# Attention's result computed transposed, with v held in TensorE and probabilities divided ahead of their transposes

## What was changed

Before, `attend` held a head's transposed probabilities and moved 64 columns of v through them; the result had tokens on partitions, VectorE divided it by the sums of the probabilities while taking it from PSUM, and TensorE transposed it. Now VectorE divides the probabilities themselves, ahead of their transposes. `attend` holds 64 columns of v and moves 128 columns of probabilities, so the result comes out transposed, two heads one above the other in 128 partitions of a bank; VectorE copies it straight to `attnT`.

```diff
--- before.py
+++ after.py
@@ -97,7 +97,6 @@
         hT = scratch(0, 0, KD * T).rearrange("p (k t) -> p k t", k=KD)
         kn = scratch(1, 0, TT * DA).rearrange("p (a n) -> p a n", a=TT)
         qn = scratch(1, 1024, TT * DA).rearrange("p (a n) -> p a n", a=TT)
-        attn = kn
         attnT = scratch(1, 1024, KA * T).rearrange("p (k t) -> p k t", k=KA)
         qT = scratch(2, 0, KA * T).rearrange("p (k t) -> p k t", k=KA)
         kT = scratch(2, 1024, KA * T).rearrange("p (k t) -> p k t", k=KA)
@@ -181,7 +180,7 @@
 
         names = """gain_in consts inv_ok ident_ok vec_row_ok vec_ps vec_ok x_rms x_norm xT_ps hT_dve hT_act
             idx_ps iw_ps idx_sb iw_sb k_ps q_ps kq_sq kq_ss kq_rms kq_norm dots_ps relu_ok mask_ok v_ps v_sb kT_ps kT_sb qT_ps qT_sb logit_ps masked negmax prob_ok uT_ps uT_sb
-            gate_ps gate_sb probT_ps probT_sb attn_ps attn_ok attnT_ps attnT_sb diff_ok
+            gate_ps gate_sb prob_share probT_ps probT_sb attn_ps attnT_sb diff_ok
             pooled_ps pooled_sb branch_ps merge_ok mergedT_ps mergedT_sb out_ps x1_ok x1_rms
             x1T_ps x1T_act x1T_dve rw_ok logits2_ps rt_top rt_exp rt_ok weight_ok logits2_read weightT_ps weightT_sb first_pick place_ps
             place_ok most_ok result_dve result_act stored bias_ok""".split()
@@ -833,19 +832,20 @@
                 dve.wait_ge(s["masked"], H * (tt + 1))
                 nc.vector.tensor_scalar(neg_max[:, tt, :], max_l[:, tt, :], -1.0, None, ALU.mult).then_inc(s["negmax"], 1)
 
+            for tt in range(TT):
+                keys = slice(KEY_AT[tt], KEY_AT[tt] + KEYS[tt])
+                dve.wait_ge(s["prob_ok"], H * (tt + 1))
+                chain.link(nc.vector.reciprocal(den[:, tt, :], den[:, tt, :]))
+                inv = den[:, tt, :].rearrange("p (h a) -> p h a", a=1).to_broadcast([P, H, KEYS[tt]])
+                nc.vector.tensor_tensor(probs[:, :, keys], probs[:, :, keys], inv, ALU.mult).then_inc(s["prob_share"], 1)
+
             dve.wait_ge(small_in, 16 * 7)
             gain = vecs[:, V_G2:V_G2 + KD].rearrange("p (k a) -> p k a", a=1).to_broadcast([P, KD, E])
             nc.vector.tensor_tensor(rw[:, :, :], rw[:, :, :], gain, ALU.mult).then_inc(s["rw_ok"], 1)
 
             for tt in range(TT):
-                dve.wait_ge(s["prob_ok"], H * (tt + 1))
-                chain.link(nc.vector.reciprocal(den[:, tt, :], den[:, tt, :]))
                 dve.wait_ge(s["attn_ps"], tt + 1)
-                inv = den[:, tt, :].rearrange("p (h a) -> p h a", a=1).to_broadcast([P, H, HD])
-                nc.vector.tensor_tensor(heads(attn[:, tt, :]), heads(bank[tt][:, :]), inv, ALU.mult).then_inc(s["attn_ok"], 1)
-            for tt in range(TT):
-                dve.wait_ge(s["attnT_ps"], tt + 1)
-                nc.vector.tensor_copy(attnT[:, :, tt * P:(tt + 1) * P], bank[6 + tt][:, :].rearrange("p (k t) -> p k t", k=KA)).then_inc(s["attnT_sb"], 1)
+                nc.vector.tensor_copy(attnT[:, :, tt * P:(tt + 1) * P], bank[tt][:, :].rearrange("p (k t) -> p k t", k=KA)).then_inc(s["attnT_sb"], 1)
 
             dve.wait_ge(s["gate_sb"], 4 * TT)
             for j in range(2 * TT):
@@ -1113,25 +1113,26 @@
                 mm.then_inc(s["probT_ps"], 1)
 
             def attend(tt):
-                for h in range(H):
+                for j in range(KA):
                     for kb in range(tt + 1):
-                        at = PROB_AT[(tt, h, kb)]
-                        mm = pe.matmul(bank[tt][:, h * HD:(h + 1) * HD], probsT[:, at:at + P], v[:, kb, h * HD:(h + 1) * HD],
-                                       start=(kb == 0), stop=(kb == tt))
+                        for h in (2 * j, 2 * j + 1):
+                            at = PROB_AT[(tt, h, kb)]
+                            mm = pe.matmul(bank[tt][HD * (h % 2):HD * (h % 2 + 1), j * P:(j + 1) * P], v[:, kb, h * HD:(h + 1) * HD],
+                                           probsT[:, at:at + P], start=(kb == 0), stop=(kb == tt), skip_group_check=True)
                 mm.then_inc(s["attn_ps"], 1)
 
             pe.wait_ge(s["masked"], 2 * H)
             gate(0, 0)
             gate(0, 1)
             pe.wait_ge(s["uT_sb"], 2)
-            pe.wait_ge(s["prob_ok"], H)
+            pe.wait_ge(s["prob_share"], 1)
             transpose_probs(0)
             transpose_probs(1)
             gate(1, 0)
             pe.wait_ge(s["probT_sb"], 2)
             attend(0)
             gate(1, 1)
-            pe.wait_ge(s["prob_ok"], 2 * H)
+            pe.wait_ge(s["prob_share"], 2)
             transpose_probs(2)
             transpose_probs(3)
             gate(2, 0)
@@ -1142,11 +1143,7 @@
             pe.wait_ge(s["probT_sb"], 6)
             attend(1)
             gate(3, 0)
-            for tt in range(TT):
-                pe.wait_ge(s["attn_ok"], tt + 1)
-                for j in range(KA):
-                    mm = pe.transpose(bank[6 + tt][:, j * P:(j + 1) * P], attn[:, tt, j * P:(j + 1) * P], ident[:, :])
-                mm.then_inc(s["attnT_ps"], 1)
+            pe.wait_ge(s["attnT_sb"], TT)
             pe.wait_ge(small_in, 16 * 7)
             pe.wait_ge(s["diff_ok"], G)
             for g in range(G):
```

## The computation

```python
logits = jnp.einsum('bthd,btkhd->bhtk', qb, ksel) * scale
p = jax.nn.softmax(jnp.where(valid[:, None], logits, -jnp.inf), axis=-1)
y_attn = jnp.einsum('bhtk,btkhd->bthd', p, vsel)
...
merged = sig(g_attn) * (y_attn @ w_branch_attn) + sig(g_pool) * (y_pool @ w_branch_pool)
x = x + merged @ w_out
x = x + moe(rmsnorm(x))          # top 4 of 32 experts, 12.6 MB of weights each
```

## Baseline

| | |
|---|---|
| time, median of 3 runs | 1143.26 us (1141.15 to 1143.31) |
| time of the profiled execution | 1138.21 us |
| span of the profiled execution | 1136.5 us |
| TensorE busy | 1084.6 us (95%) |
| VectorE, ScalarE, GpSimd busy | 196.1, 140.1, 14.9 us |
| read from HBM | 431.14 MB |

### Profiler output for the unedited kernel

The page is one execution under the profiler, slowest core; times in us unless marked ns, Lnnn a source line. Parts: engine busy times, 40 slices in busy tenths (PEclk is TensorE's granted clock), DMA queues, the critical chain, the costliest instruction groups (busy, mean ns, idle before and its releaser), DMA issues.

```text
span 1136.5 us, 11852 instructions
## 1 busy us (share of the span) xinstructions
PE 1084.6 (95%) x4926; PEld 424.7 (37%) x4926; DVE 196.1 (17%) x503; ACT 140.1 (12%) x287; POOL 14.9 (1%) x34
## 2 busy tenths in 40 slices
PE   7999999999999999999999999999999999999997
PEld 5474544633333333333333333333333333333332
DVE  1630011312211111111111111111111111111101
ACT  2114111201100011010000000000000000000001
POOL 0004000000000000000000000000000000000000
PEclk9999999999999999999999999999999999999998
DMA  9824526799999999999999999999999999999995
GB/s 348 319 107 148 217 78 252 285 414 431 426 428 427 428 429 426 430 428 429 428 428 428 429 428 428 429 427 430 428 429 428 427 430 428 429 428 430 428 424 206
DMA packets 42069, 432.49 MB, mean 381 GB/s; under 512 B 4268, under 2 KB 5824, under 8 KB 17344
## 3 DMA queue, kind: packets, MB, share of 16 engines
q1 hardware_dynamic: 40416, 431.26, 90.6%
q10 hardware_dynamic: 1632, 0.95, 0.3%
HBM read 431.14 MB, written 1.05 MB: 380 GB/s over the span
## 4 chain that ended last, share of the span: by engine, by line
PE 64%; DMA 34%; DVE 0%; issue 0%; ACT 0%; SPq 0%; DVEq 0%; ACTq 0%
DMA ring<-in_expert_w_dram 34%; PE bank L330 23%; PE bank L345 12%; PE bank L1036 9%; PE bank L354 4%; PE bank L1192 2%; PE bank L1172 2%; PE bank L320 2%; PE bank L291 2%; PE bank L336 1%; PE bank L1097 1%; PE bank L307 1%; PE bank L312 1%; PE bank L1026 1%; PE bank L1119 0%
## 5 line engine op out<-in xcount | busy, mean ns | idle before, releaser
L330 PE MATMUL bank<-ring,work 128*64 128x512 f32 x2048 | 450.3, 594 | 16.3 <-DMA ring<-in_expert_w_dram 16.2
L330 PEld LDWEIGHTS bank<-ring,work 128*64 128x64 f32 x2048 | 142.7, 137 | 321.6 <-issue 280.5
L345 PE MATMUL bank<-ring,work 128*64 128x512 f32 x1024 | 230.7, 597 | 17.3 <-DMA ring<-in_expert_w_dram 16.8
L345 PEld LDWEIGHTS bank<-ring,work 128*64 128x64 f32 x1024 | 73.0, 137 | 168.6 <-issue 134.3
L925 DVE TENSOR_SCALAR work<-bank 128x512 f32<-128x512 f32 x31 | 21.4, 692 | 458.0 <-PE bank L330 458.0
L1036 PE MATMUL bank<-ring 128*128 128x512 f32 x224 | 98.5, 594 | 0.0
L698 ACT ACTIVATE work<-work 128x512 f32<-128x512 f32 x31 | 19.5, 630 | 495.7 <-DVE work L925 495.7
L354 PE MATMUL bank<-work,putT 64*128 64x512 f32 x256 | 63.6, 615 | 1.4 <-ACT work L714 1.4
L376 DVE TENSOR_TENSOR work<-bank,vecs 128x512 f32<-128x512 f32 x32 | 22.1, 692 | 227.8 <-PE bank L307 226.7
L1036 PEld LDWEIGHTS bank<-ring 128*128 128x128 f32 x224 | 41.8, 190 | 48.4 <-issue 48.2
L291 PE MATMUL bank<-xn,pick 128*64 128x512 f32 x248 | 58.5, 592 | 0.0
(11 more groups left out here) (185 smaller groups left out, 448.2 us busy)
## 6 DMA issues: line engine op xcount, KB each, us to landing
ring<-in_expert_w_dram SPq DMA_DIRECT2D x190, 2048.0 KB, 41.9
ring<-in_w_in_dram SPq DMA_DIRECT2D x8, 2048.0 KB, 19.2
ring<-in_w_out_dram SPq DMA_DIRECT2D x2, 2048.0 KB, 7.8
ring<-in_expert_w_dram SPq DMA_DIRECT2D x3, 1024.0 KB, 42.9
ring<-in_w_branch_attn_dram SPq DMA_DIRECT2D x1, 2048.0 KB, 8.4
ring<-in_w_branch_pool_dram SPq DMA_DIRECT2D x1, 2048.0 KB, 7.8
ring<-in_w_in_dram SPq DMA_DIRECT2D x1, 1296.0 KB, 7.5
xs<-in_x_dram SPq DMA_DIRECT2D x2, 512.0 KB, 4.0
```

What stands on the lines that cost most here:

```text
L330: mm = pe.matmul(dst, hTe[:, at:at + SLOTS], w[:, col:col + BANK], start=(k == 0 and not bias_first), stop=(k == KD - 1 and bias_first), s ...
L345: mm = pe.matmul(ps_out[SLOTS * half:SLOTS * (half + 1), :], actT_e[:, at:at + SLOTS], w[:, col:col + BANK], start=(k == 0), stop=(k == KD ...
```

## On the chip

About level: a run takes 0.43% less time than it did.

| | before | after |
|---|---|---|
| time, medians of 7 runs each | 1141.49 us (1139.06 to 1143.31) | 1134.98 us (1134.36 to 1137.06) |
| time of the profiled execution | 1138.21 us | 1134.36 us |
| its span | 1136.5 us | 1132.6 us |
| TensorE, VectorE busy | 1084.6, 196.1 us | 1081.5, 199.6 us |

The ratio of after to before is 0.9957, with a 95% interval of 0.9943 to 0.9970: faster by 3.4 to 6.5 us. Both intervals hold a gain of about 4 us.

The account below looks back on a forecast made before the run. TensorE was taken to set the pace where the change acts, and the expert weight stream the end. Savings of 0.87 and 2.6 us, 3.5 in all, took 1143.26 to about 1139.8 us, range 1137.4 to 1142.4.

Parts of the forecast that it names:

- The products with v would overlap by pairs of heads, at 0.054 us an instruction instead of 0.11, and gain 2.6 us: In attention's products with v on TensorE: 48 instructions in alternating halves take 2.6 us instead of 5.25.
- The transposes of the result go, 0.87 us: On TensorE after attention: eight transposes of the attention result are removed, saving 0.87 us.
- The divisions on VectorE stay off the path: On VectorE before the probabilities' transposes: added divisions finish near 97.2 us, before even the first transposes begin at 98.7.
- The forecast of 2.8 us for the larger one: On VectorE: dividing 2048 elements per partition takes 2.8 us, judged by 0.69 us for 512 elements.
- What TensorE saves ahead of the experts moves the end one for one: TensorE's saving before 222 us moves the whole expert weight stream and the end by the same amount.
- The time itself, 1139.8 us with a range from 1137.4: Whole kernel: 1143.26 us becomes 1139.8, between 1137.4 and 1142.4; faster 0.64, same 0.31, slower 0.05.
- The sum, 3.5 us: Total TensorE saving: 0.87 us from removed transposes plus 2.6 us from overlapping products with v.

## Review

### Why the direction was right and the time was missed

The main cause: TensorE needs 2.9 us less ahead of the experts (2.33 for the products, 0.87 for the transposes, less 0.28 for the gates behind them), and the weight stream that sets the end starts and ends earlier with it. Shown by giving it back: with 2.95 us of transposes that nobody reads added to the changed kernel, its ratio to the kernel before was 1.0003 (0.9992 to 1.0015).

- *The products with v would overlap by pairs of heads, at 0.054 us an instruction instead of 0.11, and gain 2.6 us.* The mechanism was right, the term somewhat too large. The two calls took 1.02 us for 16 instructions and 1.90 us for 32, so 16 more cost 0.88 us, 0.055 each; the rest, about 0.14 us a call, is paid at entry, and another 0.14 us appears in the gate projection behind it (7.06 instead of 6.92 us). The prediction had counted 48 instructions at the steady rate and nothing for the switch of shape; the net gain was 2.33 - 0.28 = 2.05 us. That two heads overlap is shown by the order of the products: with all even heads ahead of all odd ones they took 4.77 us instead of 2.92, 0.109 us for each further instruction instead of 0.055.

  The Trainium skill's page "TensorEngine Tiling (Array Packing)" says under "Tiling Modes", Key Properties, that a change of tiling mode drains TensorE. The trace agrees: the loads of 128x64 began 0.76 us after the last load of the gate, where loads of 128x128 had followed at 0.24 us. Under "Overview", Theoretical Speedup, the page gives up to twice the rate for a dimension of 64 or less; here the products went from 5.25 to 2.92 us, 1.8 times.

- *The transposes of the result go, 0.87 us.* Right: the pooling products follow the gate projection directly, and the last copy to `attnT` ends at 132.6 us, before they begin at 138.96.

- *The divisions on VectorE stay off the path.* Right: they took 1.86 and 2.87 us and ended at 92.20 and 97.15, 6.5 and 17.4 us ahead of the transposes that read them (98.68 and 114.51). With the division alone moved ahead the time was 0.9994 (0.9985 to 1.0004) of the kernel before. The forecast of 2.8 us for the larger one, from a 512-column eviction, was close. The smaller took longer per element, 1.8 ns against 1.4; nothing waited for it.

- *What TensorE saves ahead of the experts moves the end one for one.* Right within what can be measured. In the pair of traces TensorE reached the experts 3.15 us earlier (0.22 of it not from the change) and the end came 3.9 us earlier; 0.74 us arose inside the stream, whose transfer issued at 568.85 us landed in 39.28 us instead of 40.02. A second trace of the changed kernel showed 39.74 us and the kernel before with the delay 39.49, so these 0.74 us aren't a fixed gift of the change. The delay of 2.95 us added to the kernel before cost 2.7 to 6.4 us. Over all seven traces, edited kernels included, the first up projection starts anywhere from 218.68 to 224.51 us, and the end follows it by 913.6 to 914.9 us each time.

- *The time itself, 1139.8 us with a range from 1137.4.* This step failed: 1134.98 us lies below the range. The sum, 3.5 us, had been taken from 1143.26 us, a median of three executions, and that base was too high: the kernel before measured 1141.49 us with seven executions (these three among them), 1139.39 with 29 and, on another chip, 1139.86 with 15. Its profiled execution, 1138.21 us, stood on the page all along, 5 us under that median. From 1139.4 to 1139.9 us, a saving of 3.5 us makes 1135.9 to 1136.4, beside the changed kernel's 1134.98 and 1135.75. So most of the miss of 4.8 us is the base, 3.4 to 3.9 us, and the rest, 0.9 to 1.4 us, the size of the gain. By the seven executions of each kernel alone, 1.8 us would be the base and 3.0 the size. Why the three came out high isn't shown; a lower clock in them is possible (last section).

Open: whether the gain is TensorE's 2.9 us or 1 to 2 us more. Two direct comparisons gave 3.4 to 6.5 and 2.6 to 5.2 us, and the kernel with the saving given back was at most 0.9 us (0.9992 of 1139.4) better than the kernel before. That kernel's one traced execution was 2 us late ahead of its edit, so its time may count for too much. Single executions scatter by more than that.

### What to carry to other kernels

For a product with a 64-wide operand, try holding that operand and moving the 128-wide one, with neighbours in different halves of the array: here 0.109 us an instruction became 0.055, with the order of the two halves worth 1.85 us over the 48, at a price of about 0.28 us for each change to this shape and back. If that also yields the layout the next step wants, its transposes go too, and a division by row sums can move to where VectorE is idle. For a change of 0.3% take the level of a kernel from all executions at hand, the profiled one included, and let the range hold their whole spread: the sum by rows, 3.5 us, was 0.6 us from what TensorE saved; the base was 3.4 to 3.9 us too high.

### What the runs showed of the hardware beyond that

TensorE's granted clock (the share of full speed that it is allowed) fell by half in two of the seven traced executions at the same place ahead of the experts: where TensorE waits twice for VectorE's routing (0.42 and 0.57 us) just ahead of the first up projection. Windows of the changed kernel with all even heads ahead of all odd ones, that is without overlap (length, busy time of PE, PEld, DVE, ACT, POOL, then clock, DMA share, GB/s), and the chain there:

```profile
215.00:220.00 5.00, 4.00 (x27) 2.97 (x27) 3.07 (x16) 2.14 (x5) 0.00 (x0) 0.86 1.00 428
220.00:225.00 5.00, 5.00 (x13) 1.88 (x14) 2.35 (x9) 0.00 (x0) 0.00 (x0) 0.50 0.79 334
```

```profile
217.81 3.06 PE bank L299 x16
220.87 1.81 PE bank L1224 x2
222.68 15.26 PE bank L329 x64
```

A clock of 0.50 is 1.2 GHz instead of 2.4. At full clock these three pieces took 2.10, 0.91 and 13.88 us in the changed kernel, so TensorE lost 3.24 us here. The kernel before with only the division moved ahead lost 3.2 us at the same place (3.34, 1.81 and 14.95 us), while the kernel before, with the same two waits, kept a clock of 1.00 in its trace. So one trace can be 2 us late at the first up projection, and 3 us late behind it, for a reason that no edit made.

The other five traces kept a clock of 1.00 there and fell to half clock later, in the last expert's down projection, after TensorE had waited 2.31 and 0.29 us for VectorE. The chain there in the kernel before, and then in the kernel without overlap, whose clock stayed at 1.00 after the same waits:

```profile
1119.98 8.71 PE bank L345 x32
```

```profile
1121.60 7.04 PE bank L344 x32
```

The five took 8.61 to 8.74 us for this piece and the two 7.04, so these two lost 1.6 to 1.7 us less there, after the 3.2 us ahead of it. What decides where the clock falls isn't shown.

The mean granted clock of a whole execution is known for the untraced ones as well, and goes in part with their times. Of 44 executions of the kernel before, the six with a mean clock of 0.994 to 0.996 took 1141.5 to 1143.5 us, the other 38 (0.997 to 0.999) 1137.4 to 1141.5. The changed kernel's 17 executions all had 0.997 or 0.998. Beside the 13 executions of the kernel before at 0.997 on the same chip, ten of them gain 4.0 us (1139.71 and 1135.75).

It also bears on two of the edited kernels. Without overlap, six of twelve executions had 0.999 or 1.000 and took 1135.3 to 1137.3 us; the other six (0.996 and 0.997) took 1137.7 to 1140.6, with a median of 1138.56. Those six are 0.8 us under the kernel before at 1139.39, near the 1.07 us that this kernel saves on TensorE; all twelve are 1.9 under it. In the kernel before with 27 transposes added, the four executions at 0.997 have a median of 1142.14 us, 2.75 more than 1139.39, for a delay of 2.95. No run set the clock, so this is a reading and not a test.

The divisions held up GpSimd, which prepares the pooling at that time. Its timeline in the changed kernel:

```profile
91.20 1.06 POOL L539 TENSOR_TENSOR work<-work,inv_count 128x4 f32<-128x4 f32 x1
...
95.07 2.13 POOL L539 TENSOR_TENSOR work<-xn,inv_count 128x8 f32<-128x8 f32 x1
```

These operations on 4 and 8 elements ended at 92.26 and 97.20 us, as the divisions did (92.20 and 97.15); in the kernel before the same two took 0.20 us each. With the division alone moved ahead they took 1.06 and 2.13 us again, so it is the division that holds them up. GpSimd's busy time rose from 14.9 to 17.9 us in both kernels. Its result isn't needed before the pooling products at 138.96, so nothing came of it here.
